# Strided moving operands in two projections of a gated-parallel decoder layer

## The diff under test

The GLU projections read H with a step of 8 elements, phase by phase within each tile, so that their products stand by phase in PSUM. The product of value and gate is made by tile (and one piece for the samples) and written to UC in runs of neighbouring elements. The "co" projection reads UC with a step of one phase (128 elements in pass 0, 144 in pass 1), tile by tile in token order, so that its product is in token order and meets YA with unit steps. Its tiles are now those of the other projections, and its first matmul waits for the last tile of the normalization.

```diff
-    def phased(p, ch, c):
-
-        u = by_phase(UC[:, ch, 0:8 * NB[p]], NB[p])
-        if c.s:
-            return u[:, 116:196, :].rearrange("p (s w) q -> p s w q", w=5)[:, :, 4, :]
-        u = u[:, 4 + c.c0 // 8:4 + (c.c0 + c.cn) // 8, :]
-        return u.rearrange("p (b n) q -> p b n q", n=48) if p > 0 and c.cn > 384 else u
...
+    def glu_pieces(p, ch, n0, f):
+
+
+        u = UC[:, ch, 0:8 * NB[p]].rearrange("p (q n) -> p q n", n=NB[p])
+        for tl in TILES[p]:
+            n = tl.cn // 8
+            np_ = tl.pn // 8
+            ft_ = f[:, tl.c0:tl.c0 + tl.cn].rearrange("p (q n) -> p q n", n=n)
+            ps = ps1(n0 + tl.t, tl.cn).rearrange("p (q n) -> p q n", n=n)
+            o = 4 + tl.c0 // 8
+            yield tl.t, u[:, :, o:o + np_], ft_[:, :, 0:np_], ps[:, :, 0:np_]
+            if tl.ns:
+                yield tl.t, u[:, :, 116:196].rearrange("p q (s w) -> p q s w", w=5)[:, :, :, 4], ft_[:, :, np_:n], ps[:, :, np_:n]
+
+    def uc_blocks(p, ch, tl):
+
+        u = UC[:, ch, 0:8 * NV[p]].rearrange("p (q n) -> p n q", n=NV[p])
+        return u[:, tl.c0 // 8:(tl.c0 + tl.cn) // 8, :]
...
         h_of = lambda k, tl: tl.of(H, k)
+        h_by_phase = lambda k, tl: tl.of(H, k).rearrange("p (n q) -> p q n", q=8)
...
-                proj(s, "pe_conf", "glu g", s.ps["g"], k8(s.w[0]), h_of, h_ready(p, 1))
-                proj(s, "pe_conf", "glu v", s.ps["v"], k8(s.w[1]), h_of, h_ready(p, 1))
+                proj(s, "pe_conf", "glu g", s.ps["g"], k8(s.w[0]), h_by_phase, h_ready(p, 1))
+                proj(s, "pe_conf", "glu v", s.ps["v"], k8(s.w[1]), h_by_phase, h_ready(p, 1))
...
-                proj(s, "pe_merge", "co", s.ps[0], k8(s.w[0]), lambda k, tl: tl.of(UC, k), lambda k, tl: g.wait_ge(*C.at("ln", p, tl.t, k)),
-                     [Tile(t, c0, cn, 0) for t, (c0, cn) in enumerate(LTILES[p])])
+                proj(s, "pe_merge", "co", s.ps[0], k8(s.w[0]), lambda k, tl: uc_blocks(p, k, tl), lambda k, tl: g.wait_ge(*C.at("ln", p, len(TILES[p]) - 1, k)))
...
-                for c in parts(p, s.ps["v"]):
-                    g.wait_ge(*C.at("glu v", p, i, c.t))
+                for t, u, th, val in glu_pieces(p, i, s.ps["v"], f):
+                    g.wait_ge(*C.at("glu v", p, i, t))
                     g.wait_ge(*C.at("glu tanh", p, i))
-                    e.scalar_tensor_tensor(out=phased(p, i, c), in0=in_blocks(p, c, c.of(f)), scalar=1.0, in1=in_blocks(p, c, c.ps), op0=ALU.add, op1=ALU.mult).then_inc(
+                    e.scalar_tensor_tensor(out=u, in0=th, scalar=1.0, in1=val, op0=ALU.add, op1=ALU.mult).then_inc(
                         C.sems["dve_conf"], C.up("dve_conf", "UC", p, i))
...
-                for t, (c0, cn) in enumerate(LTILES[p]):
-                    ya = YA[:, i, 0:W[p]].rearrange("p (n q) -> p q n", q=8)[:, c0 // NV[p]:(c0 + cn) // NV[p], :]
-                    g.wait_ge(*C.at("co", p, i, t))
-                    e.tensor_tensor(out=ya, in0=ps1(s.ps[0] + t, cn).rearrange("p (q n) -> p q n", n=NV[p]), in1=ya, op=ALU.mult).then_inc(
+                for c in runs(p, s.ps[0]):
+                    g.wait_ge(*C.at("co", p, i, c.t))
+                    e.tensor_tensor(out=c.of(YA[:, i, :]), in0=c.ps, in1=c.of(YA[:, i, :]), op=ALU.mult).then_inc(
                         C.sems["dve_merge"], C.up("dve_merge", "YA", p, i))
```

## What the kernel has to compute

```python
h = _rmsnorm(x, g_norm1) * (1 + scale1) + shift1
z = h @ w_in
conf_v, conf_g, rnn_x, rnn_gate, mg_a, mg_b = jnp.split(z, IN_SPLITS, axis=-1)
u = conf_v * sigmoid(conf_g)                        # GLU, 1024 channels
u, new_conf_buf = _causal_dwconv(conf_buf, u, w_conf_dw, b_conf_dw)   # width 31
u = silu(_layernorm(u, g_conf_ln, b_conf_ln))
y_a = u @ w_conf_out                                # 1024 x 1024
...
merged = sigmoid(mg_a) * y_a + sigmoid(mg_b) * y_b
x = x + gate1 * (merged @ w_out)
...
```

## Where the time went without the edit

| what | value |
|---|---|
| median of 3 runs | 1609.17 us (1609.08 to 1610.48) |
| profiled execution, its own time | 1607.24 us |
| its span, slowest core | 1605.8 us |
| PE (TensorE matmul) busy | 1337.1 us, 83% |
| DVE (VectorE) busy | 1039.7 us, 65% |
| ACT (ScalarE) busy | 810.6 us, 50% |
| POOL (GpSimd) busy | 410.5 us, 26% |

### One profiled run, no edit

The page is one execution under the profiler, slowest core; times in us unless marked ns, Lnnn a source line. Parts: engine busy times, 40 slices in busy tenths (PEclk is TensorE's granted clock), DMA queues, the critical chain, the costliest instruction groups (busy, mean ns, idle before and its releaser), DMA issues.

```text
span 1605.8 us, 22628 instructions; the slowest of 8 cores (1593.7 to 1605.8 us)
## 1 busy us (share of the span) xinstructions
PE 1337.1 (83%) x7500; PEld 714.2 (44%) x7500; DVE 1039.7 (65%) x1206; ACT 810.6 (50%) x1169; POOL 410.5 (26%) x810
## 2 busy tenths in 40 slices
PE   1689695656999799999789968754699999999996
PEld 1234353422444244444245545531256645666663
DVE  1580756766835799888486076676693449867675
ACT  3535454566115685554563455467601277654543
POOL 3171322210111264443013112010011115433320
PEclk8699887876999799999899979886799999999998
DMA  9957655862454165445645254263124334444443
GB/s 197 182 88 128 122 112 104 158 131 74 61 89 73 31 108 96 77 74 86 161 133 98 43 113 96 54 134 129 15 38 75 60 60 67 72 64 69 67 93 118
DMA packets 109264, 150.62 MB, mean 94 GB/s; under 512 B 40560, under 2 KB 56176, under 8 KB 108864
## 3 DMA queue, kind: packets, MB, share of 16 engines
q0 software_dynamic: 58304, 99.05, 39.0%
q1 hardware_dynamic: 50848, 50.14, 10.7%
HBM read 225.18 MB, written 22.94 MB: 155 GB/s over the span
## 4 chain that ended last, share of the span: by engine, by line
PE 59%; DVE 20%; ACT 8%; issue 7%; DMA 5%; POOL 1%; DVEq 0%; ACTq 0%; POOLq 0%; SPq 0%
PE psb L672 54%; PE psb L735 3%; DVE FT L1075 3%; DVE UC L1084 3%; DVE BR L1129 2%; DMA WB<-w_ada 2%; DVE GT L1056 1%; PE psb L701 1%; DVE X L1219 1%; DMA U<-u 1%; DMA XN<-xT 1%; DVE BI L1112 1%; DVE BI L1109 1%; DVE GT L1160 1%; DVE RX L1075 1%
## 5 line engine op out<-in xcount | busy, mean ns | idle before, releaser
L672 PE MATMUL psb<-H,WB 128*128 128x384 bf16 (+1 forms) x4000 | 773.8, 353 | 41.1 <-ACT H L826 27.6
L672 PEld LDWEIGHTS psb<-H,WB 128*128 128x128 bf16 x4000 | 395.0, 99 | 401.1 <-issue 75.1
L1201 DVE SCALAR_TENSOR_TENSOR FT<-UPB,PV,FT 128x896 f32<-128x896 bf16 (+2 forms) x288 | 274.5, 972 | 86.4 <-ACT FT L965 54.9
L963 ACT ACTIVATE UPB<-psb 128x128 bf16<-128x128 f32 (+5 forms) x175 | 118.2, 675 | 149.9 <-PE psb L672 149.2
L672 PE MATMUL psb<-GV,WB 128*128 128x384 bf16 (+1 forms) x960 | 184.6, 350 | 1.0 <-DVE GV L1208 1.0
L1084 DVE SCALAR_TENSOR_TENSOR UC<-FT,psb 128x128 bf16<-128x128 f32 (+5 forms) x28 | 79.1, 2988 | 149.9 <-PE psb L672 149.9
L965 ACT ACTIVATE FT<-psb,PV 128x128 f32<-128x128 f32 (+5 forms) x175 | 150.5, 860 | 18.3 <-DVE GV L1208 18.3
L735 PE MATMUL psb<-U,MX 128*128 128x192 bf16 (+1 forms) x640 | 68.8, 284 | 77.3 <-DVE MX L1100 50.2
L672 PEld LDWEIGHTS psb<-GV,WB 128*128 128x128 bf16 x960 | 94.3, 98 | 84.8 <-issue 4.2
L999 DVE SCALAR_TENSOR_TENSOR X<-psb,MOD,X 128x384 f32<-128x384 f32 (+4 forms) x113 | 90.5, 818 | 35.9 <-PE psb L672 35.8
L1237 POOL DMA_DIRECT2D WB<-w_in x104 | 55.8, 542 | 202.8 <-PE psb L672 175.7
(11 more groups left out here) (129 smaller groups left out, 1582.9 us busy)
## 6 DMA issues: line engine op xcount, KB each, us to landing
WB<-w_in POOLq DMA_DIRECT2D x104, 256.0 KB, 6.5
WB<-w_up POOLq DMA_DIRECT2D x96, 256.0 KB, 4.1
WB<-w_ada POOLq DMA_DIRECT2D x48, 256.0 KB, 11.7
WB<-w_dn POOLq DMA_DIRECT2D x48, 256.0 KB, 4.5
WB<-w_ro POOLq DMA_DIRECT2D x32, 160.0 KB, 4.0
XN<-xT SPq DMA_DIRECT2D x3, 1536.0 KB, 20.8
X<-xT SPq DMA_DIRECT2D x1, 4608.0 KB, 16.3
yT<-X SPq DMA_DIRECT2D x3, 1536.0 KB, 6.1
```

The costliest lines, as they stand in the source:

```text
L672: mm = e.matmul(ps1(n, tl.cn), lhsT=wb(m)[:, k, :], rhs=rhs(x, tl), start=x == 0, stop=x == len(ks) - 1)
L963: e.activation(out=windows(UPB[:, s.sl, :], 2, c, 2), in_=c.ps, func=AF.Copy).then_inc(C.sems["act_up"], C.up("act_up", "UPB", p, i))
L1201: e.scalar_tensor_tensor(out=c.of(f), in0=windows(UPB[:, s.sl, :], 2, c, tap), scalar=pv("wfd", i * 3 + tap), in1=c.of(f), op0=ALU.mult, o ...
```

## Forecast, written ahead of the run

The convolution's channel loop (GLU projection, VectorE product, masks, convolution, memory bounce) was taken as bound, with TensorE not full. Some 38 us off the chain, 8 given back, 3 for YA and a later start summed to 31 less: 1578 us, range 1556 to 1790.

## On the chip

Change in run time: +32.1%.

The kernel after takes 2128.21 us (median of 4 runs, 2125.02 to 2129.65) against 1609.83 us before (also 4 runs): a ratio of 1.3214, 95% interval 1.3191 to 1.3237. It is 518 us slower. The profiled execution has a span of 2128.3 us on its slowest core. Four executions of the kernel before that ran beside the experiments, with the cores of one die at a lower granted clock, took 1626 to 1791 us, and nothing is compared with them.

A forecast was written before the change was run, and what follows sets the result against it.

The forecast's parts named there:

- strided operands stream like contiguous ones: TensorE's projections: strided moving operands were assumed to stream as now, 16 matmuls of 512 columns in about 3.6 us.
- The other side: GLU and other projections: strided reads cost TensorE more and the kernel gets slower; chance of slower 0.46.
- Doubling each strided column: Both projections: each strided column costs twice, GLU gaining 124 us, the other 68 us, about 60 paid back; about 1710 us.
- anything above 1800 us: Both projections: at a higher price per strided column than double, the time passes 1800 us; no separate chance given.
- The part on VectorE: VectorE's products of each pass's mixer: the change takes away scattered writes, UC falling 79 to about 32 us, YA 84 to 25.
- UC products: VectorE's GLU product into UC, on the convolution loop: 79 us falling to about 32.
- YA products: VectorE's products with YA: 84 us falling to about 25, little of which ended a wait.
- 38 us off the chain: GLU product into UC: some 38 of its about 48 us on the chain that ended last would go.
- 8 us of it lost again to waits: Behind the GLU product: waits on ScalarE give back perhaps 8 us of the chain's saving.
- 3 us for YA: YA products on VectorE: some 3 us of their shortening reaches the end time.
- 2 us for the later start: The projection starts after the last normalized tile, about 1 us later in each pass.

## Review

### Why the prediction was wrong

The main cause of the 518 us: with a step of 8 elements or more, TensorE's moving operand streams at 1.76 ns a column instead of 0.42 ns, so that a matmul of 512 columns takes 0.90 us instead of 0.22 us. It was forecast that the kernel would take 1578 us, 31 us less, with 1790 us as the upper end; it took 2128 us. The changed kernel with nothing but the two reads put back to unit step took 1574.4 us, so the reads alone cost 554 us, and everything else in the change gained 35 us.

The step of the prediction that failed is the one on which its sum was said to rest, that strided operands stream like contiguous ones, 16 matmuls of 512 columns in about 3.6 us; strided, 16 take 14.4 us (0.90 us each). The matmul groups that read H and UC grew by 392 and 175 us, 567 us together, and with the GLU projections changed alone the kernel took 1957.9 us, with the other projection changed alone 1784.4 us; the two losses add up to the whole within about 5 us.

The other side was named too, but at the wrong price. Doubling each strided column was taken as its strongest form, at about 1710 us, and anything above 1800 us only mentioned. That sum also seems to count part of the saved VectorE time twice: 192 us more on 1609 us, with 60 us paid by TensorE's idle time and by the saved VectorE time, make 1741 us; 1710 us come out only with the 31 us of VectorE's saving taken off beside the 60. Of the measured 567 us, 13 us fell into idle time and 35 us were saved. The price itself is 4.2 times, 0.900 against 0.216 us from one start to the next. For the 256 GLU matmuls of 512 columns that is 175 us, for the 384 of 384 columns, at 0.52 us more each, about 200 us: 375 of the 392 us. The remaining 17 us are, by an estimate, contiguous matmuls of the same group at the low clock: 199 of them followed each other at 0.43 us (512 columns) or 0.32 us (384), against 94 before the change, where the others take 0.22 and 0.16 us; that makes some 19 us.

Four explanations that lie near fell. The clock: it does fall to 1.2 GHz in the strided stretches, but the matmul takes 1076 ns at a granted 1.00 and 1080 ns at 0.50. Contention: those two stretches had a DMA share of 1.05 and of 0.00, and VectorE busy 66% and 9% of the time. The finer pieces, waits and later start: with these and unit-step reads the kernel is 35 us faster than before. The cut into short rows: unit-step runs of 8 elements cost nothing, and rows of 16 with a step of 32 are no dearer than rows of 64 with a step of 8 (0.87 and 0.91 us).

What decides is how many columns share a piece of 16 bytes. In a run of the kernel before whose GLU projections read H with another step in each channel, 512 columns at steps of 2, 4 and 8 elements took 0.23, 0.46 and 0.91 us, and steps of 16 and 32 no more than 0.93 us; runs of 2 neighbours cost what a step of 4 costs. All of it fits, within 5% from one start to the next, about 1.76 ns for each fresh piece, hidden behind the stream as long as that is slower; by 1.76 against 0.42 ns a column this takes, as an estimate, some 4 columns of bf16 from each piece at 2.4 GHz. The Trainium skill, "SBUF — State Buffer", section "Door 1: The DMA port swizzle", states lines of 16 bytes and a penalty for each access that crosses to a new one; the runs here agree. The same section of the Trainium skill asks for at least two hits on a line and gives 8 bf16 elements as how far one can stride for free. Here two hits (step 4) cost 2.1 times and a step of 8 elements 4.2 times, so the measurement decides.

The part on VectorE was right. UC products were to fall from 79 to about 32 us and fell to 26.6 us; YA products were to fall from 84 us (78.0 us with overlaps counted once) to about 25 us and fell to 21.3 us. And with unit-step reads the forecast gain of 31 us came out as 35 us. That the gain comes with the GLU product, as the prediction had it, is borne out: with the GLU projections changed alone the loss was 43 us less than their matmuls grew, with the other projection changed alone it was all of the 175 us of its matmuls. The single terms of the sum (38 us off the chain, 8 us of it lost again to waits, 3 us for YA, 2 us for the later start) were not measured, so that their sum lies so near is in part luck.

There was a hint in the rows that the prediction had: VectorE's scattered products rose by 1.09 us (4.11 to 5.21 us) for 256 more columns, 4.3 ns a column, against about 1.05 ns for the tap operations of the same widths. That showed scattered access to SBUF as dear on one engine, and was read as a cost of VectorE's writes, from which the change was to escape; that a read by TensorE could pay too was held to be a matter of chance. It was a hint and no more: the cause of VectorE's price was not tested.

### What to carry to other kernels

A scattered access moved from one engine to another is not removed: price it on the engine that gets it, per column times the number of times it is read (each column of H 16 times here, for 8 output chunks of gate and value), before counting the saving. Here some 109 us of VectorE work (79.1 and 78.0 us down to 26.6 and 21.3 us), of which 35 us reached the end, were paid for with 567 us of TensorE time. If an order by phase is wanted, keep unit-step runs of 8 bf16 elements in the moving operand (free here), or reorder once where the operand is written; the second was not tried.

### What the runs showed of the hardware that was not expected

- A moving operand costs about 1.76 ns per fresh 16 bytes of a partition, the same at 2.4 and at 1.2 GHz; steps of 16, 32 and 64 bytes, and of 256 and 288 bytes, all cost 0.86 to 0.93 us for 512 columns or their equal.
- In such a stretch the granted clock falls from 1.00 to 0.50 although the trace shows TensorE busy without a gap (8.00 of 8 us); with steps of 4 elements, at 0.46 us a matmul, it was 1.00 in pass 0.
